# Epsilon of the norms on ScalarE, pooling mixer transposed on TensorE, FFN units in another order

**Trace summary.** The page is one execution under the profiler, slowest core; times in us unless marked ns, Lnnn a source line. Parts: engine busy times, 40 slices in busy tenths (PEclk is TensorE's granted clock), DMA queues, the critical chain, the costliest instruction groups (busy, mean ns, idle before and its releaser), DMA issues.

```text
span 4837.1 us, 81576 instructions; the slowest of 8 cores (4817.3 to 4837.1 us)
## 1 busy us (share of the span) xinstructions
PE 4558.8 (94%) x30098; PEld 2704.3 (56%) x30098; DVE 1709.9 (35%) x2946; ACT 1194.1 (25%) x2330; POOL 628.7 (13%) x1098
## 2 busy tenths in 40 slices
PE   7987999999999899996999978999999998999799
PEld 4544656555555455553646555665565654656364
DVE  2235333364232542334232334232633235232522
ACT  2123222222121421223212213121222224121321
POOL 2101111111010210112111101010110112010210
PEclk9998999999999999998999989999999999999899
DMA  8467728265363543525547275553663737536451
GB/s 166 82 100 132 129 49 146 51 111 98 54 111 58 109 88 59 101 51 77 100 103 129 53 134 88 100 100 71 104 113 54 122 56 120 88 59 113 67 95 42
DMA packets 309138, 445.43 MB, mean 92 GB/s; under 512 B 172351, under 2 KB 217599, under 8 KB 308734
## 3 DMA queue, kind: packets, MB, share of 16 engines
q0 software_dynamic: 87696, 319.79, 39.3%
q1 hardware_dynamic: 221054, 120.43, 11.8%
HBM read 705.68 MB, written 18.60 MB: 150 GB/s over the span
## 4 chain that ended last, share of the span: by engine, by line
PE 85%; DMA 5%; DVE 4%; issue 3%; ACT 2%; SPq 1%; POOL 0%; DVEq 0%; ACTq 0%; POOLq 0%
PE ps L179 85%; DVE big L179 4%; ACT big L179 2%; DMA big<-xg 1%; DMA big<-big 1%; DMA xg<-big 1%; DMA big<-xp 1%; SPq L135 0%; DMA big<-wst 0%; POOL big L179 0%; DMA o_sp_n<-big 0%; DVEq L78 0%; SPq L133 0%; ACTq L78 0%; POOL big L135 0%
## 5 line engine op out<-in xcount | busy, mean ns | idle before, releaser
L179 PE MATMUL ps<-big 128*128 128x384 bf16 (+9 forms) x30098 | 4558.8, 323 | 268.8 <-DVE big L179 105.5
L179 PEld LDWEIGHTS ps<-big 128*128 128x128 bf16 (+2 forms) x30098 | 2704.3, 99 | 2122.9 <-issue 359.4
L179 DVE TENSOR_TENSOR big<-ps,big 128x384 bf16<-128x384 f32 (+6 forms) x1423 | 880.5, 620 | 2010.8 <-PE ps L179 1975.5
L179 ACT ACTIVATE big<-ps 128x384 f32<-128x384 f32 (+5 forms) x1480 | 825.3, 561 | 2759.7 <-PE ps L179 2730.7
L135 POOL DMA_DIRECT2D big<-wst x608 | 327.8, 554 | 2422.6 <-PE ps L179 2410.7
L179 DVE SCALAR_TENSOR_TENSOR big<-big 128x1024 f32<-128x1024 f32 (+7 forms) x567 | 581.8, 1031 | 159.0 <-POOL big L179 95.3
L179 ACT ACTIVATE big<-big 128x1024 bf16<-128x1024 f32 (+6 forms) x403 | 335.8, 848 | 857.5 <-DVE big L179 777.0
L179 POOL TENSOR_TENSOR big<-big 128x1 f32<-128x1 f32 (+1 forms) x434 | 288.2, 665 | 1713.1 <-DVE big L179 1712.3
L179 DVE TENSOR_SCALAR big<-big 128x1 f32<-128x1 f32 (+2 forms) x432 | 77.8, 182 | 769.2 <-ACT big L179 748.6
L179 DVE TENSOR_TENSOR big<-big 128x384 bf16<-128x384 f32 (+12 forms) x116 | 77.5, 671 | 57.1 <-ACT big L179 26.8
L179 DVE SCALAR_TENSOR_TENSOR big<-big,ps 128x384 bf16<-128x384 f32 (+1 forms) x64 | 27.7, 433 | 63.6 <-PE ps L179 50.5
(11 more groups left out here) (6 smaller groups left out, 1.1 us busy)
## 6 DMA issues: line engine op xcount, KB each, us to landing
big<-wst POOLq DMA_DIRECT2D x608, 512.0 KB, 8.2
big<-gains SPq DMA_DIRECT2D x52, 512.0 KB, 5.9
big<-xg SPq DMA_DIRECT2D x48, 284.0 KB, 6.7
big<-xp SPq DMA_DIRECT2D x16, 512.0 KB, 5.3
yp<-big SPq DMA_DIRECT2D x16, 512.0 KB, 2.9
big<-xg SPq DMA_DIRECT2D x16, 283.0 KB, 9.9
xg<-big SPq DMA_DIRECT2D x32, 96.0 KB, 3.8
big<-xgs SPq DMA_DIRECT2D x12, 256.0 KB, 6.3
```

The lines of the kernel that those rows point to most:

```text
L179: return lambda e: getattr(e, name)(*args, **kwargs)
```

**Starting point.**

- time, median of 3 (lowest to highest): 4840.51 us (4838.81 to 4901.89)
- profiled execution, its own time: 4838.62 us
- its span, slowest core: 4837.1 us
- TensorE matmul busy: 4558.8 us (94%)
- VectorE busy: 1709.9 us (35%)
- ScalarE busy: 1194.1 us (25%)
- GpSimd busy: 628.7 us (13%)

**Task.**

```python
def rmsnorm(x, g):
    xf = x.astype(jnp.float32)
    y = xf * lax.rsqrt(jnp.mean(xf * xf, axis=-1, keepdims=True) + EPS)
    return (y * g.astype(jnp.float32)).astype(x.dtype)

def swiglu(x, w_in, w_down):
    a = x @ w_in
    gate, up = jnp.split(a, 2, axis=-1)
    return (jax.nn.silu(gate) * up) @ w_down

# in trunk(), for each layer i
f = swiglu(rmsnorm(h, g[0]), ffn_w_in[i, 0], ffn_w_down[i, 0])
h = h + FFN_HALF * rmsnorm(f, g[1])
xm = rmsnorm(h, g[2])
# m = conformer_conv | short_gated_conv | chunk_gmlp | multiscale_pool of xm
h = h + rmsnorm(m, g[3])
f = swiglu(rmsnorm(h, g[4]), ffn_w_in[i, 1], ffn_w_down[i, 1])
h = h + FFN_HALF * rmsnorm(f, g[5])

# in multiscale_pool(): windows 2, 4, 8, 16 on four groups of 256 channels
pooled.append((end[..., sl] - start) / cnt)
diff = jnp.concatenate(pooled, axis=-1) - x.astype(jnp.float32)
y = jnp.einsum("blgc,gcd->blgd", diff, w_group).reshape(bsz, length, D_MODEL)
return y * scale, ext[:, -POOL_PAD:]
```

**Patch.** Epsilon is added by a ScalarE activation (Identity with a bias tile and a scale) in `rstd`; the bias column is `nhalf[:, 4:5]` or, for the half-step norms, `nhalf[:, 5:6]` with scale 4. In the pooling layer every token's FFN input is transposed on TensorE with a delay of 4.0 in the schedule. The second FFN of that layer leads with four weight pairs instead of three: the first two pairs are used with the first column tile, then with the second, then the other two pairs with both, then all four with the third.

```diff
--- before.py
+++ after.py
@@ -607,12 +607,8 @@
 
         def rstd(P, a, half=False):
             sc = stt[0:P, a:a + 1]
-            if half:
-                p.op('dve', I.tensor_scalar(out=sc, in0=sc, scalar1=EPS, scalar2=4.0, op0=ALU.add, op1=ALU.mult),
-                     reads=[('ss', a)], writes=[('ss', a)])
-            else:
-                p.op('dve', I.tensor_scalar(out=sc, in0=sc, scalar1=EPS, scalar2=None, op0=ALU.add),
-                     reads=[('ss', a)], writes=[('ss', a)])
+            p.op('act', I.activation(out=sc, in_=sc, func=AF.Identity, bias=nhalf[0:P, 4 + half:5 + half], scale=4.0 if half else 1.0),
+                 reads=[('ss', a), 'eps'], writes=[('ss', a)])
             p.op('pool', I.tensor_tensor(out=sc, in0=sc, in1=nhalf[0:P, 0:1], op=ALU.pow),
                  reads=[('ss', a), 'nh'], writes=[('ss', a)])
 
@@ -807,11 +803,15 @@
                      reads=[pids[1], ('sg', k)], writes=[('g', nt.idx, j)])
                 S.pump()
 
-            for ahead in (nts[:2], nts[2:]) if lead > 2 else [[nt] for nt in nts]:
-                for q in range(lead):
-                    for jj in range(2):
-                        for nt in ahead:
-                            unit(q, jj, nt)
+            if lead > 2:
+                order = [(q, nt) for nt in nts[:2] for q in range(2)]
+                order += [(q, nt) for q in range(2, lead) for nt in nts[:2]]
+                order += [(q, nt) for q in range(lead) for nt in nts[2:]]
+            else:
+                order = [(q, nt) for nt in nts for q in range(lead)]
+            for q, nt in order:
+                for jj in range(2):
+                    unit(q, jj, nt)
             for q in range(lead):
                 w_free((g_, 'fi', l, s, q, 0), (g_, 'fi', l, s, q, 1))
             gains_fn()
@@ -1616,7 +1616,7 @@
             gf, gfid = w_get((g_, 'gpf', 0), [D], F32)
             yield from post(t, mp, mpids, gm, gmid, False)
             yield 1.2
-            yield from pre(t, gf, gfid, 4.0 if t.idx in (6, 7) else 't')
+            yield from pre(t, gf, gfid, 4.0)
 
 
 
@@ -1624,7 +1624,8 @@
         p.op('pool', I.affine_select(out=identf, in_=identf, compare_op=ALU.not_equal, fill=1.0, base=0, pattern=[[-1, 128]], channel_multiplier=1),
              reads=['identf'], writes=['identf'])
         p.op('dve', I.tensor_copy(out=identb, in_=identf), reads=['identf'], writes=['identb'])
-        p.op('dve', I.memset(nhalf, -0.5), writes=['nh'])
+        p.op('dve', I.memset(nhalf[:, 0:4], -0.5), writes=['nh'])
+        p.op('dve', [I.memset(nhalf[:, 4:5], EPS), I.memset(nhalf[:, 5:6], 4.0 * EPS)], writes=['eps'])
         p.op('dve', I.tensor_copy(out=msum.rearrange("p (a b) -> p a b", a=2)[0:64], in_=identf[0:64, 0:64].unsqueeze(1).broadcast_to([64, 2, 64])),
              reads=['identf'], writes=['msum'])
         p.op('dve', I.tensor_copy(out=msum.rearrange("p (a b) -> p a b", a=2)[64:128], in_=identf[64:128, 64:128].unsqueeze(1).broadcast_to([64, 2, 64])),
@@ -1790,7 +1791,7 @@
                         lent_close((g_, 'hi', 0), [('hi', 0), ('hi', 1)])
                         w_free((g_, 'dwb', 0), (g_, 'gpm', 0), (g_, 'gpf', 0))
                         gains_f1()
-                    ffn_in(g_, l, 1, nts, 3, gains_d)
+                    ffn_in(g_, l, 1, nts, 4, gains_d)
                 if l < 3:
                     ffn_down(g_, l, 1, taus, spawn_f)
                 else:
```

**After the run.** Run time stayed within half a per cent, down by 0.47%.

The ratio of the changed kernel to the kernel before is 0.9953, with a 95% interval of 0.9933 to 0.9973: 23 us of 4840.5, about half of the forecast. A second measurement gave 0.9951 (0.9918 to 0.9983). The median of all executions, 4858.47 us against 4871.2 for the kernel before beside it, contains executions in which one die (four of the eight cores) ran at a lower clock; the ratio leaves those out, and the undisturbed ones took 4817.77 and 4821.01 us.

The account below looks back on a forecast made before the run. TensorE, busy for 94% of the span, was taken to set the end. From 4840.5 us, 37 net at the pooling layer and 7 for the epsilon were subtracted, giving about 4796 us, range 4772 to 4822.

Parts of the forecast that it names:

- pooling part: Second FFN's entry in the pooling layer, both position groups: transposes on TensorE and new unit order save about 37 us net.
- The two waits at the pooling layer: TensorE's 27.95 and 24.90 us waits for DMA transposes at the second FFN's entry, expected to shrink to 2 to 6 each.
- the transfer itself: Second group's pooling wait: last needed normalisation began at 4578.39, TensorE started at 4593.36, so most was called transfer.
- The order of the units: Pooling layer's second FFN: four first units need only the first column tile, about 11 us of matmuls while the second readies.
- the step that failed: Epsilon from VectorE to ScalarE: 7 us taken back of the 105.5 us that TensorE waits for VectorE.
- 432 additions of 182 ns: Additions for which VectorE stood 769.2 us behind ScalarE's sums of squares; ScalarE would get 400 more instructions, perhaps 80 us.
- The rival on the slow side: Pooling layer's second FFN, started 25 us earlier, may wait for weight loads instead: about 4852 us; no separate chance given.

**Why the prediction was right in its pooling part and wrong in the sum.**

**The measured outcome.** The kernel became faster by 0.47% (ratio 0.9953, 0.9933 to 0.9973), about 23 us where 44 were forecast. The cause of the gain is the twelve transposes of the pooling layer that left the DMA for TensorE: with them alone the kernel took 0.9927 of the time before, 35 us less. The shortfall of 21 us lies nearly all in the epsilon on ScalarE: 2 us are missing from the pooling part, 7 are the saving that the forecast took for the epsilon, and the other 12 lie within overlapping intervals. The epsilon there let GpSimd issue weight loads about 0.5 us earlier, into DMA transposes in flight, and TensorE's waits for such transposes in the other layers rose from about 4 to about 22 us a core. With the epsilon back on VectorE the ratio was 0.9927. With the epsilon left on ScalarE and GpSimd held back by an idle operation, those waits were 2.9 us a core and the ratio 0.9897 (0.9837 to 0.9956), about 50 us less than before: near the forecast's 44, though that kernel is not the one that was forecast.

**The two waits at the pooling layer** were named right, and the saving was sized right. The forecast took 52.9 us of waiting down to 8, plus 7.6 us for the transposes: 37 net. On core 4 the idle time in the two stretches 2190 to 2330 and 4440 to 4640 us fell from 74.5 to 21.3 us (sums of the bracketed idles in its timeline), the waits of 32.11 and 24.73 us for DMA among them. TensorE's matmuls of this width take 87 ns each in the trace after (764 in 66.7 us), so 96 of them cost 8.4 us, against 7.6 forecast. The transposes alone, measured: 35 us (24 to 47).

What the forecast did not ask is why a transpose took so long there. It read most of the wait as "the transfer itself". In the kernel before, on core 3 from 4560 to 4594 us, two transposes and six weight loads were under way together:

```profile
big<-wst POOLq DMA_DIRECT2D x6, 512.0 KB, 21.6
big<-big SPq DMA_TRANSPOSE x2, 20.8
```

The two took 20.8 us from issue to landing (the median), where a transpose that met no load had its packets through in 1.5 us. So transposes beside weight loads were slow before the change too, and in the changed kernel it came to that, on a smaller scale, in the other layers.

**The order of the units** was given a share in this: the first four units, 11 us, were to cover the rest. Alone it saved 17 us (0.9964) while the transposes were still DMAs. On top of the transposes on TensorE it added nothing that can be seen: 0.9927 with it and without, each to 0.0025 or better.

**The epsilon, the step that failed.** The forecast said that freeing VectorE would give back 7 of the 105.5 us that TensorE waits for VectorE, and that the rest is off TensorE's path; it put the effect on DMA transfers at nothing, without a reason. The first half held: with the epsilon alone moved, TensorE's waits for VectorE and ScalarE fell by 10 and 8 us a core. The second half did not. The waits for DMA transposes rose by 18 us a core, 56.3 to 74.1, and the ratio was 1.0006 (0.9992 to 1.0020). The forecast looked at what the engines of the norm chain (ScalarE, VectorE, GpSimd) would do to each other and not at what else GpSimd, the last of them, issues. GpSimd's queue holds the weight loads too. At one entry of the second group the weight load was issued 0.52 us earlier in relation to TensorE (18.17 us to 17.65 us into the same run of matmuls), its first packet came 0.67 us before the transpose's last would have begun, the transpose took 4.6 us instead of 1.5, and TensorE waited 7.03 us instead of 2.51. All eight cores show the same at that entry: 88 or more weight packets among those of the transpose after the change, none before.

Two sizes of this part were off as well. The row that was read as 432 additions of 182 ns holds 384 epsilon additions of 152 ns and some larger operations, and on ScalarE they took 113 us and not about 80. Neither is what ate the saving.

**That this is the mechanism** is shown by an idle GpSimd operation of 0.22 us behind each power in the changed kernel. Nobody reads its output, yet the waits for transposes fell from 22 to 2.9 us a core and the ratio to 0.9897 (0.9837 to 0.9956), against 0.9951 (0.9918 to 0.9983) for the changed kernel on the same chip; the median span of a core fell by 17 us, clear of the scatter of both. At the entry that was read packet by packet on all cores, at most 15 weight packets were left among the transpose's 1024. The multiplication that feeds the transpose is not later after the change (16.01 us into the run, 16.13 before), so a slower norm chain isn't the reason.

The Trainium skill bears on this. The page "DMA: Bandwidth & Descriptors", section "Issuing engines are not separate DMA queues", says that DMAs started by different engines run on the same 16 DMA engines and interleave with each other; by that rule, the trace agrees: 88 packets of a load issued by GpSimd began among the 1024 of a transpose issued by SyncE. Its section "Queues, rings and completion order" says that a DMA engine takes turns between queues packet by packet. What the trace shows beside it is that, at that entry on core 3 after the change, the load's packets took 322 ns in the median and the transpose's 18 ns; no run here tests how the engine takes turns or separates this from other causes of the slowdown.

**The rival on the slow side**, that the FFN would wait for its weights once it started earlier, didn't come: TensorE's waits for `wst` are 8.5 us a core after and 7.9 before, and the longest in the pooling stretches is 1.44 us.

**The slowest core.** The mean span of the eight cores fell by 29 us in the profiled executions (4830.1 to 4801.0), the slowest core's by 21. In these executions the slowest core was 7 us above the mean before and 15 us after. What makes the cores differ was not pursued, and it may be chance.

**Left open**: by how much the epsilon on ScalarE costs time in the changed kernel. The 12 us between 0.9953 and 0.9927 lie within overlapping intervals, and alone it measured as no change. TensorE's idle time doesn't add up to 12 us either. Against the kernel with the epsilon back, the changed kernel waits 18 us a core more for transposes and 16 us less for VectorE and ScalarE; another 9 us are in the loads of `xg`, a DRAM buffer of another layer, which differ by 8 us between two traces of the changed kernel, so they can't be put down to the epsilon. Open too is why the idle operation, which delayed the weight load's issue by only 0.14 us, delayed its first packet by 0.2 to 1.2 us. In the first group the entry at about 495 us behaves like the three: no wait for transposes before, with epsilon back or with the idle operation, 0.3 to 8.5 us in the two traces of the changed kernel; it was not read packet by packet. The wait at about 315 us (up to 6.0 us) also stands in kernels with the epsilon on VectorE and is something else.

**What to carry to other kernels.**

When an operation leaves an engine of a chain, ask not only who waited in it but what the last engine of the chain issues next: here GpSimd took the power and also issued the weight loads, and half a microsecond moved a load into a transfer on TensorE's path. When a wait is for a small transfer, look at what shares the DMA engines with it before calling the transfer slow. A DMA transpose that TensorE waits for at a phase's entry is worth moving to TensorE where its cost (here 8 us of matmuls against 53 us of waiting) is small. And when a saving comes out at half, compare each releaser's total on every core with the kernel before: the new waits were small, three of 5 to 7 us, and stood in layers that the diff doesn't mention.

**What the runs showed of the hardware.**

- A DMA transpose of 1024 packets took 1.5 us alone and 4.6 us when the packets of a 512 KB weight load began 0.7 us before its end; from issue to landing the median of two went from 5.8 to 9.3 us and the load's own from 7.0 to 10.0 us. Beside six such loads, two transposes took 20.8 us in the median from issue to landing.
- Some tenths of a microsecond lay between a collision and none. In the changed kernel first weight packets at 19.26 to 19.59 us into the run of matmuls collided (88 to 113 packets, eight cores, two traces); with the idle operation, at 19.76 to 20.44 us, they hardly did (0 to 15). Where the border lies is not known: one at 19.73 us, with epsilon alone on ScalarE, still collided (93 packets).
- Adding epsilon to 128x1 values took 294 ns on ScalarE and 152 ns on VectorE.
- An idle operation on GpSimd (128x1, 0.22 us, 384 times) made this kernel faster, 0.9897 against 0.9951: the weight load's issue, which stands behind it in GpSimd's order, came 0.14 us later.
